# A hybrid decoder block on eight cores: one load released by another wait, one weight split moved between engines, one step of attention output regrouped

## The diff under test

Three edits:

1. `load_prefix(2)` and `(3)` wait for `ke_ok` (both chunks' scaled k written on DVE) where they waited for `score_pe` (both chunks' scores done on PE).
2. `lo_on_pool` no longer has `g` 2; DVE writes its low part right after the last tap, ahead of that of `v_again` 0.
3. All sixteen products of the own output stand inside output unit 5, two pairs ahead of each of its parts; unit 6 has none. Both averages `gn_mean` stand together between the halves of unit 6, and unit 7 follows whole. On ACT the high part of unit 0 comes behind both squares. On SP, `g_row` and `h_sb` are issued behind units 6 and 7.

```diff
-    return i in {"v": (1, 3), "g": (0, 1, 2), "v_again": (), "out": ()}[name]
+    return i in {"v": (1, 3), "g": (0, 1), "v_again": (), "out": ()}[name]
...
                 elif n >= 2:
-                    sp.wait_ge(score_pe, 2 * TT)
+                    sp.wait_ge(ke_ok, TT)
...
-            for u in range(first_g + 2 * RING, UNIT_AT["out", OUT_ORDER[2]]):
+            for u in range(first_g + 2 * RING, UNIT_AT["out", OUT_ORDER[4]]):
                 load_unit(u)
...
-            for u in range(UNIT_AT["out", OUT_ORDER[2]], UNIT_AT["up", 8]):
+            for u in range(UNIT_AT["out", OUT_ORDER[4]], UNIT_AT["up", 8]):
...
-                if i == 0:
-                    w_high("out", 0)
+            w_high("out", 0)
...
-            w_lows(("v_again", 0))
+            w_lows(("g", 2), ("v_again", 0))
...
-            def out_unit_and_heads(k, i):
-
-                for t in range(TT):
-                    for b in range(2):
-                        o_ins = own_out_part(i, t, b)
-                        ins = out_part(k, t, b)
-                o_ins.then_inc(o_pe, 1)
+            def out_unit_and_heads(k):
+
+                for i in range(2):
+                    for c in range(TT):
+                        for a in range(PAIRS):
+                            o_ins = own_out_part(i, c, a)
+                        ins = out_part(k, i, c)
+                    o_ins.then_inc(o_pe, 1)
                 ins.then_inc(w_used, 1)
...
-            out_unit_and_heads(5, 0)
+            out_unit_and_heads(5)
             pe.wait_ge(cn_lo, 2)
-            out_unit_and_heads(6, 1)
+            for b in range(2):
+                out_part(6, 0, b)
             gn_mean(0)
-            for b in range(2):
-                out_part(7, 0, b)
             gn_mean(1)
             for b in range(2):
-                ins = out_part(7, 1, b)
+                ins = out_part(6, 1, b)
             ins.then_inc(w_used, 1)
+            out_unit(7)
             pe.wait_ge(gn_lo, 1)
             out_unit(0)
```

## The computation

```
xn = rmsnorm(x);  proj = xn @ w_in            # q, k, v, g, z, conv inputs
log_a = log_sigmoid(z @ w_gate_up + b) / 16   # decay of the linear attention
S_t = diag(a_t) S_{t-1} + k_t^T v_t;  o_t = q_t S_t
o_gla  = rmsnorm(o_t) * silu(g)
o_conv = silu(groupnorm(conv31(c_in * sigmoid(c_gate))))
h = x + concat(o_gla, o_conv) @ w_out
h = h + relu(rmsnorm(h) @ w_mlp_in)^2 @ w_mlp_out
return rmsnorm(h)
```

## Baseline

| what | us |
|---|---|
| median of 3 runs | 423.29 (422.0, 423.29, 426.2) |
| profiled execution | 421.69 |
| its span on the slowest core (core 4) | 420.0 |
| spans of cores 0 to 7 | 419.6, 415.7, 415.4, 419.7, 420.0, 416.0, 415.1, 419.2 |
| PE busy on core 4 | 396.2 (94%) |
| DVE, ACT, POOL busy on core 4 | 267.0, 256.1, 179.7 |

### One profiled run, no edit

How to read it: one execution, slowest core, us unless ns; L and a number is a source line. 1 busy time by engine, 2 the same in 40 slices (tenths; PEclk the granted TensorE clock), 3 DMA queues, 4 the chain that set the end, 5 groups by cost and what they waited for, 6 DMA issues and landing times.

```text
span 420.0 us, 7031 instructions; the slowest of 8 cores (415.1 to 420.0 us)
## 1 busy us (share of the span) xinstructions
PE 396.2 (94%) x2566; PEld 355.3 (85%) x2566; DVE 267.0 (64%) x526; ACT 256.1 (61%) x418; POOL 179.7 (43%) x145
## 2 busy tenths in 40 slices
PE   5999989599999999899989899999999999999993
PEld 5899978498889999788568899999999888888882
DVE  1727899678889989759355776767777432332234
ACT  2568797578988875469453666656666533344434
POOL 3866473277878888700002222242224224223323
PEclk9799999889999999999999999999999999999999
DMA  7975694544445521165634486765565665666632
GB/s 169 324 181 170 174 294 137 150 151 151 147 155 163 165 76 50 52 201 142 252 108 150 117 181 231 227 189 167 194 185 172 195 201 198 170 207 190 190 101 101
DMA packets 21206, 71.17 MB, mean 169 GB/s; under 512 B 3170, under 2 KB 3220, under 8 KB 21172
## 3 DMA queue, kind: packets, MB, share of 16 engines
q1 hardware_dynamic: 21172, 70.72, 56.1%
HBM read 69.66 MB, written 1.05 MB: 168 GB/s over the span
## 4 chain that ended last, share of the span: by engine, by line
PE 73%; DMA 8%; ACT 7%; DVE 5%; POOL 4%; issue 2%; SPq 0%; POOLq 0%; ACTq 0%; DVEq 0%
PE acc L112 23%; PE acc L114 22%; PE acc L113 22%; DMA w_raw<-w_units 4%; POOL w_lo L525 2%; ACT w_hi L672 2%; DMA xo_raw<-x_own_tr 2%; DMA xn_raw<-x_nat 1%; DVE w_lo L1030 1%; PE acc L1830 1%; ACT xn_hi L715 1%; PE acc L1696 1%; DVE mt_lo L1319 1%; PE acc L1499 1%; ACT junk L725 1%
## 5 line engine op out<-in xcount | busy, mean ns | idle before, releaser
L672 ACT ACTIVATE w_hi<-w_raw 128x1024 fp32r<-128x1024 f32 x94 | 99.1, 1057 | 90.4 <-PE acc L114 72.1
L1030 DVE TENSOR_TENSOR w_lo<-w_raw,w_hi 128x1024 fp32r<-128x1024 f32 x64 | 79.4, 1243 | 84.4 <-ACT w_hi L672 84.3
L525 POOL TENSOR_TENSOR w_lo<-w_raw,w_hi 128x1024 fp32r<-128x1024 f32 x30 | 75.2, 2505 | 130.6 <-ACT w_hi L672 130.6
L112 PE MATMUL acc<-hT_hi,w_hi 128*128 128x256 f32 x240 | 68.3, 284 | 0.0
L113 PE MATMUL acc<-hT_lo,w_hi 128*128 128x256 f32 x240 | 68.0, 284 | 0.0
L114 PE MATMUL acc<-hT_hi,w_lo 128*128 128x256 f32 x240 | 68.0, 283 | 0.0
L1018 DVE SCALAR_TENSOR_TENSOR acc<-u_sb,cw_col,acc 128x256 f32<-128x256 f32 x116 | 50.9, 481 | 0.0
L112 PE MATMUL acc<-w_hi,ff_hi 128*128 128x512 f32 x128 | 49.9, 390 | 0.0
L113 PE MATMUL acc<-w_lo,ff_hi 128*128 128x512 f32 x128 | 49.9, 390 | 0.0
L114 PE MATMUL acc<-w_hi,ff_lo 128*128 128x512 f32 x128 | 49.9, 390 | 0.0
L114 PEld LDWEIGHTS acc<-hT_hi,w_lo 128*128 128x128 f32 x240 | 46.1, 192 | 0.0
(11 more groups left out here) (260 smaller groups left out, 893.1 us busy)
## 6 DMA issues: line engine op xcount, KB each, us to landing
w_raw<-w_units SPq DMA_DIRECT2D x94, 512.0 KB, 4.4
xt_raw<-x_tr SPq DMA_DIRECT2D x14, 512.0 KB, 3.9
xn_raw<-x_nat SPq DMA_DIRECT2D x14, 512.0 KB, 4.0
xo_raw<-x_own_tr SPq DMA_DIRECT2D x4, 288.0 KB, 8.0
kz_raw<-w_kz SPq DMA_DIRECT2D x4, 272.0 KB, 7.9
own_nat<-x_nat SPq DMA_DIRECT2D x2, 512.0 KB, 10.2
h_sb<-x_nat SPq DMA_DIRECT2D x2, 512.0 KB, 10.2
out<-hn SPq DMA_DIRECT2D x4, 256.0 KB, 2.3
```

The source lines that it names most:

```text
L112: nc.tensor.matmul(out, w_hi, x_hi, start=first, stop=False)
L525: nc.gpsimd.tensor_tensor(w_lo[:, slot, :], w_raw[:, slot, :], w_hi[:, slot, :].bitcast(F32), ALU.subtract).then_inc(w_lo_ok[slot], 1)
L672: nc.scalar.activation(w_hi[:, slot, :], w_raw[:, slot, :], ACT.Copy).then_inc(w_hi_ok, 1)
L1030: nc.vector.tensor_tensor(w_lo[:, slot, :], w_raw[:, slot, :], w_hi[:, slot, :].bitcast(F32), ALU.subtract).then_inc(w_lo_ok[slot], 1)
```

## On the chip

Change in run time: -1.1%.

The changed kernel takes 417.53 us (median of 4 runs, 416.98 to 418.93) where the kernel before takes 422.8 us beside it (median of 4, 422.0 to 426.2): a ratio of 0.9885 on record, 95% interval 0.9849 to 0.9921 (the quotient of the two medians is 0.9875). The forecast was 416.6 us, faster. In the profiled executions the longest span falls from 420.0 to 416.1 us, and the slowest core is now core 3.

A forecast was written before the change was run, and what follows sets the result against it. PE, busy 94% of the span, was taken as the bound. Core 0, slowest after 1.5 + 1.6 + 0.5 + 1.4 + 0.5 = 5.5, brings the longest span down 5.9: 422.5 - 5.9 = 416.6 us, range 413.4 to 420.0.

The forecast's parts named there:

- Part 1: Prefix loop head: earlier load of tile 2 cuts the stall to 1.45 us; worth 2.4 us on core 4, 1.5 on core 0.
- Core 2 shows this case already: Prefix loop head: core 2's 1.50 us stall and 94.7 us stretch to the averages taken as what other cores would reach.
- The prediction's own sign of error: Prefix loop head: the forecast is wrong if it runs at a low clock for much longer than 4 us.
- Two groups of cores: Whole span: cores 0, 3, 4, 7 ended at 419.2 to 420.0 us, the others at 415.1 to 416.0.
- Part 2: Low part of `g` 2 moved from POOL to DVE: removes PE's 1.57 us wait; taken as 1.6 us, bounds 0.4 and 1.6.
- Part 3: Output projection: regrouped own products save 0.5 us in switches; waits for unit 6 (0.90 on core 4) and unit 0 (1.37) go.
- its term for the switches: Output projection: fewer changes between the two kinds of product, worth 0.1 to 0.9 us, taken as 0.5.
- the rival of DVE: Behind `g` 2: DVE becomes the bound, PE waits ahead of the transposes, 1.2 us comes back, 417.8 us; chance 0.12.
- that of the late attention output: In front of output unit 0: Ln and Exp pairs lengthen the chain, 1.4 us stay, 418.0 us; chance 0.10.
- core 0 had its gain in part 1: Rival at the prefix loop head: part 1 gives core 0 nothing, its stall being already 2.57 us; 418.1 us, chance 0.06.
- That the clock is kept: Rival at the prefix loop head: PE keeps its full clock, gaining 1.7 us more, 414.9 us; chance 0.12.
- the rival "slower": Prefix loop head: clock stays low far longer, about 12 us more eats the 5.9 us gain; beyond 422.5 us, chance 0.03.

The follow-up runs named there:

- the kernel with the later gain row: The changed kernel with the last gain row's load issued ahead of weight unit down 8 instead of up 8; ratio 0.9852 to the kernel before.
- The filled kernel: The changed kernel plus 12, 2 and 8 identity transposes on PE into a free bank at the prefix loop's head; ratio 0.9829 to the kernel before.
- edit 1 alone: The kernel before with only the load of prefix tiles 2 and 3 released by `ke_ok`; ratio 0.9996 to the kernel before.
- The reordered head: The changed kernel with `log_decay(0)`, `la_low(0)`, `prefix_z(1)` earlier on DVE and `xt_high(2)`, `la_high(0)` ahead of `x_square(2)` on ACT; ratio 0.9808 to before.

## Afterwards

### Why the prediction came out as it did

**The waits.** All four waits that were to go went: for tile 2 on ACT, at g 2, at unit 6 and at unit 0. `log_decay(0)` was late next, and the stall that stays is 1.50 to 1.53 us on seven cores and 1.27 on one, forecast 1.45.

**Part 1 is the term that was mis-sized.** The stretch from PE's stop to the averages was to become core 2's 94.7 us everywhere. It became 94.62 on core 0 (a gain of 1.6, forecast 1.5), but 95.86 on core 4 (1.24, forecast 2.4), and core 2 itself went from 94.70 to 95.92 with the same stall. On the mean it gave 0.44 us where the forecast's pattern (all cores at 94.7) asks 1.04. The failing step is "Core 2 shows this case already": one core's stretch was taken as the outcome, when it held one draw of how long the clock stays low. The prediction put the price of the clock on core 2 at 1.7 us. By the same sum cores 0 and 1 now pay about that (core 0: 2 x (0.29 + 0.50 + 0.06) = 1.7), and the other six twice as much (core 4: 2 x (0.38 + 0.50 + 0.50 + 0.33) = 3.4). The prediction's own sign of error, a low clock at the head for much longer than 4 us, was met on these six: core 4 is low from 80 to 88 us. In the kernel with the later gain row, whose head is the same, seven cores took 94.4 to 94.7 us and one 95.8, and by the same sum the seven paid 1.7 us and the one 3.4; so 94.7 is what a core takes that draws the short low clock. The filled kernel shows that this length makes nearly all of the spread there.

**The slowest core.** Two groups of cores were read as a trait of the cores, and core 0 was to be the slowest at 414.1. Which cores get the late load changes with each execution. Core 3 became the slowest at 416.1: its keys ended 1.25 us later than before (77.50, from 76.25), the low clock was of the long kind, and the up-phase wait cost 1.07. Core 4 went from 420.0 to 414.9: 1.24 + 1.67 + 2.78 - 0.59 = 5.1 us, forecast 6.8.

**Part 2** gave 1.67 us on core 4 (25.50 to 23.83), forecast 1.6, and the cover behind it held: DVE's later queue cost 0.17 + 0.23 + 0.15 us, of which 0.23 was there before. Two splits behind `xn_lo` took 4.10 us together, where one alone takes 1.21 (187.03 on the same core): the first, that of `g` 2, was done at 173.65, 1.08 us behind POOL's end at 172.57 as the prediction had it, and both by 174.79, while POOL's `xn_lo` kept its 2.40 us. The Trainium skill, "SBUF — State Buffer", section "Who interferes with whom", has such a pair of instructions exclude each other, and these rows agree to within 0.2 us (two splits alone would take 2.4 us behind POOL's end, these took 2.2). What the prediction costed at nothing and was not nothing is the earlier load of `v_again` 2: it removes waits of 0.24 to 1.09 us for `m_sb` that some cores of the kernels without edit 2 have.

**Part 3** gave 2.78 us on core 4, forecast 2.8, but that the sum came out is luck: its term for the switches, 0.5 us, has nothing behind it. A pair with a part took 1.53 us before, two pairs with a part take 198.76 - 196.39 = 2.37 now; less the 0.69 of the part that is 0.84 for four plain products and 1.68 for eight, 0.21 each, however many changes there are between plain and split products. So 4 x 2.37 + 4 x 0.69 = 12.2 is no less than 8 x 1.53. The forecast had taken a row of two products for one step. Read singly they start at 196.39, 196.60, 196.80, 197.02 and 197.22, as far apart at a change from state to score as inside a row. (The step of 0.25 from score to part is short only because the part's first product starts 0.03 us behind the last plain one; its second then follows by 0.31, where 0.23 is usual.) The same reading made unit 5 8.8 us long, where it is 205.76 - 196.39 = 9.4.

The 0.5 us belong to the waits. On core 2 before, without a wait for unit 6 (PE):

```profile
196.03 0.49 PE L1754 MATMUL acc<-q_in,state 64*128 64x128 f32 x2
...
214.25 0.50 PE L112 MATMUL acc<-w_hi,mix_hi 128*128 128x512 f32 x1 [1.38 <-DVE mix_lo L1359]
```

That is 18.22 us, and cores 1, 5 and 6 take the same to 0.01. Cores 0, 3, 4 and 7 took 0.71, 1.22, 1.15 and 1.16 us more, where their rows give 0.46, 0.95, 0.90 and 0.90 for unit 6: a wait costs some 0.25 us more than the idle time in its row. That time counts from the end of the last product, but products of 0.39 us start 0.69 / 3 = 0.23 us apart, so the first 0.16 us of a delay do not show in it. The wait for unit 0 leaves the same: 18.22 - 1.38 - 16.58 = 0.26. With both, nothing is left for the switches or the averages side by side. That the move on SP would not be needed for unit 6 was right.

**The rivals.** Neither the rival of DVE nor that of the late attention output came, and core 0 had its gain in part 1. That the clock is kept did not come either, though the filled kernel shows it to be worth 1.0 to 2.8 us. The low clock of the rival "slower" came on six cores, but cost far less than that rival asked. The wait of the up phase was in no rival; it costs up to 1.07 us on the slowest cores. The lower end of the range adds up to 414.9 - 0.4 - 0.8 = 413.7 from its three terms and not to 413.4; the time is clear of either.

**Open:** why the loads of edit 1 alone landed late. In its profiled execution the late `v_again` 2 explains 0.3 us of the mean, its later stages another 0.4. Over four executions its mean core still gains 0.4 us, about what its stretch gains, and its slowest core 0.1, so a gain of that size (uncertain by 0.3) may well be there on the mean, and can't be told from nothing in the time. Why the low clock lasts longer on one core than on another was not tried either.

### What to carry to other kernels

When eight cores each draw their own delays, the time is that of the worst draw: a wait removed on half of the cores may not show until the other waits that make a core slow are gone too, so price an edit on each core's stretch, and then ask which core is slowest without it. A stall of PE at the head of this loop cost its own length and then the low clock behind it; where the stall stayed, idle work on PE into a free bank gave the second part back. And one core's stretch is one draw: look at it on all cores and in more than one execution before it becomes a term of a sum. Behind a removed wait stands the next one in the same queue: here it paid to name it and reorder DVE and ACT as well.

### What was not expected of the hardware

- Gaps of 1.3 to 1.5, 0.36 and 0.5 to 1.05 us with 1.5 us of small products between them lowered the granted clock on all eight cores of the changed kernel (the sum over its stretches puts the loss at 1.7 us on two of them and 3.4 us on six, an estimate); with 22 transposes of 0.12 us in the gaps it stayed at 1.00.
- The reordered head, with 0.22, 0.36 and 1.24 us of gaps, kept the full clock on three cores and lost it on five, in one execution of one program.
- A wait of PE in the output projection cost some 0.25 us more than the idle time in its row (0.71, 1.22, 1.15 and 1.16 us for 0.46, 0.95, 0.90 and 0.90).
- Plain products of the attention output start 0.20 to 0.22 us apart, whether their rows change from 64 to 128 or not, and a pair of four with a split part takes no more than the sum of both (1.53 = 4 x 0.21 + 0.69).
